# Mixer head of a two-layer decoder: ScalarE's copy of x moved ahead of the first weight pieces

### Which function is being tuned?

```python
def mixer_sublayer(x, ...):
    hn = rms_norm(x, norm_g)
    proj = hn @ w_in                       # 1024 x 6728
    ...                                    # three attentions: norm, rope, scores, softmax, values
    merged = (jax.nn.sigmoid(ga) * (o_a @ w_proj_a) + jax.nn.sigmoid(gb) * (o_b @ w_proj_b)
              + jax.nn.sigmoid(gc) * (o_c @ w_proj_c))
    return x + merged @ w_out

def reference(x, ...):
    for l in range(DEPTH):                 # DEPTH = 2
        x = mixer_sublayer(x, ...)
        hn = rms_norm(x, norm_ffn[l])
        x = x + hier_moe(hn, ...)          # 32 experts, top 2 inside the top group
    return x
```

### What was edited?

ScalarE's program at the head of each layer is put in another order. Before: three high parts, the copy of tile 0 to `xs`, `x_out(0)`, `x_out(1)`. After: the copy of tile 0, high part 0, `x_out(0)`, high part 1, `x_out(1)`, high part 2. The squares and the root follow in both. The waits for buffers at the top stay where they are, and no instruction is added or left out.

```diff
                 pass_begins(act, p0, 8)
                 pass_begins(act, p0, 9)
-                for n in range(LEAD):
-                    split_hi(n)
-
                 act.wait_ge(combined, p0 * PAIRS + 1)
                 for h in range(2):
                     last = nc.scalar.activation(chunked(xs[:, 0, :, P // 2 * h:P // 2 * h + P // 2]),
                                                 bank[h][:, :].rearrange("q (p c) -> q p c", c=KD), ACT.Copy)
                 last.then_inc(xs_act, 1)
+                split_hi(0)
                 x_out(0)
+                split_hi(1)
 
                 act.wait_ge(xs_dve, L + 1)
                 x_out(1)
+                split_hi(2)
                 act.wait_ge(x_act, NT * (L + 1))
                 roots_of_squares(0, qkv_flat[:, 0:D])
```

### Where does the old version spend its time?

How to read it: one execution, slowest core, us unless ns; L and a number is a source line. 1 busy time by engine, 2 the same in 40 slices (tenths; PEclk the granted TensorE clock), 3 DMA queues, 4 the chain that set the end, 5 groups by cost and what they waited for, 6 DMA issues and landing times.

```text
span 1514.5 us, 18328 instructions
## 1 busy us (share of the span) xinstructions
PE 1378.2 (91%) x6608; PEld 796.9 (53%) x6608; DVE 550.6 (36%) x1118; ACT 420.6 (28%) x672; POOL 348.3 (23%) x152
## 2 busy tenths in 40 slices
PE   6878799989999999989867888999999999999997
PEld 5666678744444444434356666786444444443433
DVE  5976743431111211211169677444212112121111
ACT  5344464411111111111154444554111111111111
POOL 4844556500000000000057455574000000000000
PEclk9989999999999999999988899999999999999999
DMA  6433417869999999999934334289799999999995
GB/s 227 160 118 112 167 64 286 355 289 428 428 427 428 428 428 428 426 428 426 365 116 160 111 112 167 89 308 381 293 427 427 428 428 428 428 427 428 427 428 240
DMA packets 71277, 479.74 MB, mean 317 GB/s; under 512 B 11920, under 2 KB 12944, under 8 KB 46352
## 3 DMA queue, kind: packets, MB, share of 16 engines
q1 hardware_dynamic: 70464, 477.86, 77.1%
q10 hardware_dynamic: 720, 0.63, 0.1%
HBM read 477.42 MB, written 1.05 MB: 316 GB/s over the span
## 4 chain that ended last, share of the span: by engine, by line
PE 60%; DMA 16%; DVE 12%; DVEq 5%; issue 3%; ACT 3%; SPq 0%; ACTq 0%
PE bank L905 22%; DMA ring<-w_e_up 16%; PE bank L946 12%; PE bank L657 5%; PE bank L658 5%; PE bank L659 5%; PE bank L960 3%; DVE xs L1307 2%; PE bank L873 2%; DVEq L1311 1%; DVE xs L1309 1%; DVE qkv L1317 1%; PE bank L758 1%; PE bank L727 1%; DVE y_lo L1629 1%
## 5 line engine op out<-in xcount | busy, mean ns | idle before, releaser
L1197 POOL TENSOR_TENSOR w_lo<-ring,w_hi 128x1024 fp32r<-128x1024 f32 (+1 forms) x144 | 338.7, 2371 | 683.7 <-ACT w_hi L1025 683.2
L905 PE MATMUL bank<-ring,units 128*64 128x512 f32 x2048 | 459.7, 602 | 19.6 <-DMA ring<-w_e_up 14.3
L905 PEld LDWEIGHTS bank<-ring,units 128*64 128x64 f32 x2048 | 148.1, 138 | 281.9 <-issue 278.1
L946 PE MATMUL bank<-ring,qkv 128*64 128x512 f32 x1024 | 226.8, 594 | 4.1
L657 PE MATMUL bank<-w_hi,h_hi 128*128 128x512 f32 (+1 forms) x448 | 182.5, 407 | 8.4 <-ACT qkv L1068 6.7
L658 PE MATMUL bank<-w_lo,h_hi 128*128 128x512 f32 (+1 forms) x448 | 177.2, 395 | 0.0
L659 PE MATMUL bank<-w_hi,h_lo 128*128 128x512 f32 (+1 forms) x448 | 176.1, 393 | 0.0
L1025 ACT ACTIVATE w_hi<-ring 128x1024 fp32r<-128x1024 f32 (+1 forms) x144 | 143.2, 1013 | 69.0 <-PE bank L659 57.0
L946 PEld LDWEIGHTS bank<-ring,qkv 128*64 128x64 f32 x1024 | 84.7, 137 | 125.6 <-issue 125.6
L1174 ACT ACT_TABLE_LOAD x32 | 41.1, 1283 | 308.2 <-PE bank L905 308.2
L1629 DVE TENSOR_TENSOR y_lo<-bank,y_hi 128x512 fp32r<-128x512 f32 x64 | 44.3, 692 | 212.6 <-ACT y_hi L1180 179.6
(11 more groups left out here) (193 smaller groups left out, 1375.5 us busy)
## 6 DMA issues: line engine op xcount, KB each, us to landing
ring<-w_e_up SPq DMA_DIRECT2D x64, 2048.0 KB, 26.1
ring<-w_e_gate SPq DMA_DIRECT2D x64, 2048.0 KB, 25.9
ring<-w_e_down SPq DMA_DIRECT2D x62, 2048.0 KB, 25.3
ring<-w_in SPq DMA_DIRECT2D x26, 2048.0 KB, 8.0
ring<-w_out SPq DMA_DIRECT2D x4, 2048.0 KB, 9.9
ring<-w_proj_c SPq DMA_DIRECT2D x4, 1024.0 KB, 7.3
ring<-w_e_down SPq DMA_DIRECT2D x4, 1024.0 KB, 38.9
ring<-w_proj_a SPq DMA_DIRECT2D x4, 512.0 KB, 3.7
```

Of the source, the lines that this page charges most:

```text
L905: mm = nc.tensor.matmul(bank[4 + m][SLOTS * e:SLOTS * e + SLOTS, :], units[:, unit(q, u, c), SLOTS * e:SLOTS * e + SLOTS], slab(j, 2 * m + ...
L946: mm = nc.tensor.matmul(bank[7 - h][SLOTS * e:SLOTS * e + SLOTS, :], hidT[:, c, SLOTS * e:SLOTS * e + SLOTS], slab(j, 4 + e)[:, D * c + W ...
L1197: nc.gpsimd.tensor_tensor(w_lo[:, n % QBUFS, 0:w], ring[slot_of(n // 4)][:, w * (n % 4):w * (n % 4) + w], w_hi[:, n % QBUFS, 0:w].bitcast( ...
```

### How long did it take before?

| | |
|---|---|
| median of three runs | 1510.58 us |
| profiled execution | 1516.39 us, its span 1514.5 us |
| PE busy | 1378.2 us (91%) |
| DVE (VectorE) busy | 550.6 us (36%) |
| ACT (ScalarE) busy | 420.6 us (28%) |
| POOL (GpSimd) busy | 348.3 us (23%) |
| 25 to 225 us (mixer of layer 0) | PE 169.70, DVE 148.26, ACT 95.03, POOL 118.41 us busy |
| 225 to 755 us (experts of layer 0) | PE 506.69 us busy, DMA share 0.95 |

### What did the forecast say?

Each layer's mixer was taken to wait for ScalarE's copy of x at its head. Gains of 3.9 + 2.7 = 6.6 us, less about 1.6 us, gave 5.0 us: 1505.6 us, range 1502.5 to 1509.8.

### Did it help?

Run time stayed within half a per cent, up by 0.28%.

The changed kernel took 1515.9 us (median of 12 runs, 1513.13 to 1518.95) beside 1512.15 us for the kernel before (12 runs, 1508.61 to 1513.41): ratio 1.0028, 95% interval 1.0015 to 1.0041. It is slower by about 4 us; 5 us less had been forecast.

What follows compares the result with a forecast made beforehand.

Steps and rivals of the forecast that it cites:

- The copies as the first thing that TensorE waits for, layer 0: Head of layer 0: with ScalarE's copy first, both copies of x end at about 14.15 instead of 18.10, 3.9 us sooner.
- A gain of 2.7 us in layer 1: Head of layer 1: with ScalarE's copy first, the copies end at about 766.2 instead of 768.9 us.
- VectorE's loss behind the head, set at 1.6 us in all: Behind the norm, at VectorE's preparation of the rope tables: about 1.6 us taken off the 6.6 us sum.
- the two products that took 5.09 us beside GpSimd and 0.68 without: VectorE's rope tables: two small products, slow while GpSimd made low parts, taken as the sign that the engines share something.
- one more wait of up to 2.5 us a layer: VectorE behind the head: with quarters earlier, GpSimd's gap moves and VectorE may lose up to 2.5 us more per layer.
- The slow side: Both layers and later rotations: earlier low parts lock VectorE out, about 1514 us; slower by over 0.2% had chance 0.08.
- 6.6 us of head: Heads of both layers: 3.9 us in layer 0 plus 2.7 us in layer 1 from earlier copies.
- a loss of 10: Slow case: one more GpSimd piece locks VectorE out, 2.5 us at each of some four places, against 6.6.

Runs made afterwards that it cites:

- run 53: Not a follow-up run: the words count matmuls, 53 run by TensorE in the changed kernel from 0 to 25 us, against 34 in the kernel before.

### Why was the prediction wrong?

Forecast was 1505.6 us, faster by 5; measured were 1515.9 beside 1512.15 us, ratio 1.0028 (1.0015 to 1.0041).

**The main cause.** TensorE's earlier quarters took away the pause of GpSimd in which VectorE had made its rope tables. GpSimd, which makes a low part of 2.4 us for each quarter, ran six of them in a row from 24.4 to 39.4 us in layer 0, and VectorE's instructions on SBUF got one turn at each seam between two parts: the tables ended at 40.0 us instead of 34.7, though begun 3.5 us sooner (at 38.3 in a second trace). With a wait of GpSimd for the tables added to the changed kernel, and nothing else, the tables ended at 33.3 us and the kernel took 1508.47 us, ratio 0.9984 (0.9967 to 1.0002), where the changed kernel took 1516.24 in the same comparison, ratio 1.0038. With TensorE's first quarter held back instead, to 21.64 us, GpSimd paused again, the tables were ready at 28.5 us, and the ratio was 1.0011 (0.9995 to 1.0028). With GpSimd's pause filled by one repeated low part a layer in the kernel before, the time rose by 1.29% (1.0109 to 1.0148).

**The copies as the first thing that TensorE waits for, layer 0: right, a little too large.** 3.9 us had been summed, 3.0 came: the first quarter began at 18.50 instead of 21.48 us. The pair of copies took 2.36 us side by side instead of 1.90 each, and x was in PSUM 0.3 us later in this trace, so that the transposes began 3.2 us sooner; the first quarter then waited for its low part.

**A gain of 2.7 us in layer 1: wrong, none came.** The prediction took the end of ScalarE's copy for what released TensorE, since its end (768.92) lay just ahead of the transposes (769.90). But the 0.98 us between them was already a sign, with 0.05 us at the same place in layer 0. With the copies done at 767.09 TensorE still began at 770.33. Its idle time there is 11.4, 11.4, 11.3 and 10.8 us in the four traces of the two kernels, and the profile names "issue" in three of them; in the trace from which the prediction was made it names ScalarE's copy, which ended 10.5 us into the 11.44. That the body of the layer's loop starts here is plain from the code; why the engine needs the time no run here shows. The Trainium skill, "Runtime: NRT & Kernel Launch", section "Instruction fetch mechanics", says that a taken branch to a target outside the fetched window costs a fetch before execution goes on; the idle time would fit this, but no run took the branch away.

**VectorE's loss behind the head, set at 1.6 us in all: the step that failed most.** The head gave 3.0 us and the kernel came out 3.7 us slower, so that some 6.7 us were lost behind it (an estimate from a trace and the medians). The prediction saw the two products that took 5.09 us beside GpSimd and 0.68 without, and allowed one more wait of up to 2.5 us a layer. It left out that in an unbroken run of low parts a seam mostly lets only one blocked instruction through, so that the length of the run sets VectorE's end: a 0.18 us copy came to 2.39 us, and the tables ended 5.4 us later in layer 0. (It is not always one: with the pause filled, a copy of 0.18 and a product of 0.61 us slipped through at one seam behind the blocked copy.) ScalarE waits at its place in the order for VectorE's sums of squares and makes no high part meanwhile; it took their root at 43.68 and 43.33 us in the two traces of the changed kernel, 42.74 in the kernel before, and the head start was spent. The prediction also took a delay for something that is paid once. It isn't: in the second trace of the changed kernel the next squares met a low part, took 3.06 us instead of 1.29, and TensorE's second transposes of rotated heads began at 79.96 us instead of 77.84; in the first they began at 80.92. With only the sums made late in layer 0 of the kernel before (from 35.6 to 40.1 us), the first of these transposes were on time and the second 3.6 us late, since VectorE met another low part there; the time was 1518.08 us, ratio 1.0037 (1.0017 to 1.0056). The slow side had been named with this very mechanism, about 1514 us, 3.4 us slower, but was given a chance of 0.08. That its size came near the 3.7 us measured is luck in part: it set 6.6 us of head against a loss of 10, where 3.0 stood against some 6.7.

Counted at TensorE: from 0 to 25 us the changed kernel had run 53 matmuls against 34, from 25 to 165 us only 528 against 549, at the same granted clock in the second stretch (0.91). The kernel before, then the changed kernel:

```profile
0.00:25.00 25.00, 12.34 (x34) 8.31 (x35) 7.62 (x22) 12.75 (x17) 7.22 (x8) 0.86 0.79 259
25.00:165.00 140.00, 117.82 (x549) 94.78 (x548) 111.58 (x197) 62.67 (x109) 83.19 (x33) 0.91 0.34 121
```

```profile
0.00:25.00 25.00, 14.32 (x53) 9.35 (x54) 11.14 (x31) 13.72 (x18) 7.89 (x8) 1.00 0.80 259
25.00:165.00 140.00, 113.63 (x528) 91.36 (x526) 108.33 (x187) 60.76 (x108) 79.70 (x33) 0.91 0.33 121
```

These are the busy times of PE, PEld, DVE, ACT and POOL by stretch, with the numbers of instructions, then granted clock, DMA share and GB/s. The head start of 19 matmuls is gone, and two more with it.

**Which instructions are locked out.** VectorE's products and copies from SBUF to SBUF are the ones drawn out (0.18 to 2.39 us, 0.68 to 5.09 for two), while those that take their first input from PSUM are not: `h_lo` took 1.13 us for four both beside a working GpSimd (from 16.40 us) and beside an idle one (from 23.69 us in the kernel before). The Trainium skill, "SBUF — State Buffer", section "SBUF: two separate sides", calls the port pair of VectorE and GpSimd "an exclusive lock, not a bandwidth split", held for a whole instruction, and asked for by VectorE in a 2-port mode or with two SBUF inputs. The trace agrees: in the six low parts in a row of the changed kernel, 2.4 to 2.8 us each, one blocked VectorE instruction ended at each seam.

**What stays open.** How much of each difference is TensorE's clock, which fell to 1.2 GHz for some stretches of every trace; the time of one kernel spreads over 4.8 to 12.6 us where it ran 12 times or more. The kernel with the pause put back had a mean granted clock of 0.94 in 25 to 165 us, all four traces of the two kernels 0.90 or 0.91. The runs allow an estimate. Among runs of one kernel, 0.001 less mean granted clock goes with about 1.4 us more time, and the means were 0.9618 for the changed kernel, 0.9630 for the kernel before, 0.9654 with the pause put back, 0.9612 with late sums and 0.9622 with TensorE held back. Taken to the same clock, the changed kernel is about 3.7 us slower than the kernel before, the late sums 3.0 us, and the pause put back and TensorE held back 0.4 and 0.0 us, each with a standard error of 0.5 to 0.6. So the loss and its end are not the clock's alone, but the gain of 0.16% with the pause put back may be. Whether the clock follows from the fewer waits, or came by chance, the runs don't tell.

### What carries over to other kernels?

Before an engine is started earlier, look at what the pause behind it was used for: in this kernel, where GpSimd and VectorE both work from SBUF, the length of GpSimd's unbroken run set VectorE's time, and a wait that made GpSimd pause for 1.76 us was worth more than the work that it delayed. An engine that starts long after its last work, some time behind the event that seems to release it, may be waiting for its own issue; compare the small distance with the same place elsewhere in the trace before a gain is booked. And when several engines run in a fixed order, a delay of one is to be followed to the next place where it meets the other, since it may be paid again.

### What was not expected of the hardware?

- One repeated low part of 2.5 us a layer, off TensorE's path in layer 0, cost 17.8 us in all (1529.51 against 1511.71 us).
- Two engines that copied PSUM to SBUF at the same moment in layer 0 took 1.27 to 1.43 us for each half instead of 1.02 to 1.08, in all four traces in which the copies were side by side; in layer 1, side by side, they took 1.02 to 1.11. The cause was not looked for.
- TensorE is idle for 10.8 to 11.5 us between the last matmul of layer 0 and the first transposes of layer 1 in all eight traces, however early x is there.
